# First block's output projection as three f32r products, its tokens and first weights split during the attention, with fused maxima

## The edit

The output projection takes the high parts of weights and tokens times each other, high weights times low tokens, and low weights times high tokens. ScalarE and VectorE make the tokens' parts at fixed steps of the attention, the slabs' parts at its last steps and between the tiles of the projection. The two places of `w_high` lie over the expert places HIGH_SLOTS, so these stand later in the order of the places, and their first load waits for the projection's end. The maximum of each head's scores comes out of the same pass that adds the bias. (Waits on shared semaphores shift accordingly in later stages, and these hunks are left out.)

```diff
@@ -216,6 +226,8 @@
         w_third = alias("w_third", [P, SLAB], 4 * SLAB)
         w_keys = alias("w_keys", [P, 2, SLAB], 2 * SLAB)
         y_high2 = alias("y_high2", [P, DT, S])
+        y_win = alias("y_win", [P, DT // 2, S], HOT_AT)
+        y_high1 = TwoParts(y_high2[:, 0:2, :], ff_split1, y_win[:, 0:2, :], y_win[:, 2:4, :])
         w_tail = alias("w_tail", [P, SLAB], LOW_OD + 5 * S * 2)
         work = sb("work", [P, WORK])
         bank = [ctx.enter_context(nc.psum_tensor(f"bank{i}", [P, S], F32)) for i in range(8)]
...
@@ -578,13 +580,37 @@
             if part:
                 o.then_inc(sem("split_low"), 1)
 
+        def out1_half_act(act, part):
+
+            g = split_slabs[OUT1_SPLIT]
+            at = slice(SLAB // 2 * part, SLAB // 2 * (part + 1))
+            if not part:
+                loaded(act, g)
+                act.wait_ge(*high_before[OUT1_SPLIT])
+            o = act.activation(high_of(OUT1_SPLIT, SLAB)[:, at], slab_view(g)[:, at], ACT.Copy)
+            if part:
+                o.then_inc(sem("split_high"), 1)
+
+        def out1_high_act(act, k):
+
+            if k < DT // 2:
+                act.wait_ge(sem("four_copied"), k + 1)
+            else:
+                act.wait_ge(*WIN_A.out(TT * (k - DT // 2 + 1) - 1))
+            act.activation(y_high1[:, k, :], ymix[:, k, :], ACT.Copy).then_inc(sem("out_high"), 1)
+
+        def out1_low_dve(dve, k):
+
+            dve.wait_ge(sem("out_high"), k + 1)
+            dve.tensor_tensor(h_high[:, k, :], ymix[:, k, :], y_high1[:, k, :].bitcast(F32), ALU.subtract).then_inc(sem("out_low"), 1)
+
         def out2_high_act(act, k):
 
             act.activation(y_high2[:, k, :], ymix[:, k, :], ACT.Copy).then_inc(sem("out_high"), 1)
 
         def out2_low_dve(dve, k):
 
-            dve.wait_ge(sem("out_high"), k + 1)
+            dve.wait_ge(sem("out_high"), DT + k + 1)
             dve.tensor_tensor(h_high[:, k, :], ymix[:, k, :], y_high2[:, k, :].bitcast(F32), ALU.subtract).then_inc(sem("out_low"), 1)
 
         def out3_high_act(act, k):
...
@@ -659,7 +685,7 @@
         X_BANK = (2, 1)
         moe_at.append(MOE_0)
         ring_freed = sorted(range(0, RING, 2), key=lambda n: max(slot_holds[n:n + 2]))
-        moe_slots += [*HIGH_SLOTS, *CONST_SLOTS, *TAIL_SLOTS[2:], *(n + x for n in ring_freed for x in range(2)), *H_SLOTS, *NORM_SLOTS]
+        moe_slots += [*CONST_SLOTS, *TAIL_SLOTS[2:], *(n + x for n in ring_freed for x in range(2)), *HIGH_SLOTS, *H_SLOTS, *NORM_SLOTS]
         moe_w = []
         for m in range(MOE_N):
             v = slab_view(len(slabs)).rearrange("p (k n) -> p k n", k=2)
...
@@ -713,6 +739,7 @@
         ffn_w.append(plan_ffn(1))
 
         IN_SPLIT = split(in_u + in_q + [in_kv], first=[(sem("ada_used"), EARLY - 1 + i) for i in range(2)])
+        OUT1_SPLIT = split(out1_w)
         EV_SPLIT = split([ev_cq, ev_kv] + ev_dq + ev_dk + ev_dv, third=2, first=[(sem("moe_used"), n) for n in high_free])
         OUT2_SPLIT = split_into(ev_out, (3, 4, 5, 2))
         UP_SPLIT, DOWN_SPLIT = [0, 0], [0, 0]
...
@@ -832,7 +859,7 @@
                 return max(u for u, x in enumerate(self.units) if x.kind == kind)
 
         SCORE_BANKS, TURN_BANKS = [[0, 1], [2, 3]], [4, 5]
-        WIN_A = Attention(win_units, HD ** -0.5, s1, [[pt1[:, i, r, :] for r in range(2)] for i in range(2)], [7], 2, None, False)
+        WIN_A = Attention(win_units, HD ** -0.5, s1, [[pt1[:, i, r, :] for r in range(2)] for i in range(2)], [7], 2, None, False, scaled_bias=True)
         EVEN_A = Attention(even_units, None, s2, [[pt2[:, i, r, :] for r in range(2)] for i in range(2)], [6, 7], 2, WIN_A, False, pe_bias=True,
                            first_banks=([4, 5], [6, 7]))
         DIL_A = Attention(dil_units, HD ** -0.5, s3, pt3, [6, 7], 1, EVEN_A, True, scaled_bias=True)
...
@@ -1002,7 +1029,10 @@
                             o.then_inc(sem("att_scores_out"), 1)
                             a0 += w
                         dve.wait_ge(*att.scored(att.segs(u + 1) - att.seg0))
-                        max_there = mark(dve.reduce_max(st_max[:, u % 4, :], st_part if att.scaled_bias else s[:, b, :, 0:a0], AX_X))
+                        if x.lead:
+                            max_there = mark(dve.tensor_tensor(st_max[:, u % 4, :], st_part[:, :, 0], sink_b[:, x.pair::4], ALU.max))
+                        else:
+                            max_there = mark(dve.reduce_max(st_max[:, u % 4, :], st_part if att.scaled_bias else s[:, b, :, 0:a0], AX_X))
                 if 0 <= v < n:
                     dve.wait_ge(sem("att_exp"), 2 * (u0 + v + 1))
                     rec = st_rec[:, v % 4, :]
...
@@ -1047,10 +1077,10 @@
         POST = ["evpost", "fpost0", "odpost"]
         WIDE_STEPS = {"wide_act": {n: ["part", "root"] + ["kept"] * (n in LATE) for n in WIDE},
                       "wide_pe": {n: ["first", "second", "sums"] + ["spread"] * (n not in ("ffn", "fpost1")) for n in WIDE}}
-        moe_square = TwoParts(Area(TOK_AT + TT * D).take(4, S), Area(HOT_AT).take(4, S))
+        moe_square = TwoParts(*(Area(TOK_AT + TT * D + 2 * S * i).take(2, S) for i in range(2)), Area(HOT_AT + DT // 2 * S).take(2, S), square[:, 1:3, :])
         post_square = Area(DT * S).take(DT, S)
         even_square = Area(7 * SLAB).take(DT, S)
-        assert HOT_AT + 4 * S <= MOE_END
+        assert HOT_AT + 6 * S <= MOE_END
 
         def squared(name, k):
             return {"mix": hT, "ffn": moe_square, "evpost": even_square, "fpost0": hT, "fpost1": hT}.get(name, post_square)[:, k, :]
...
@@ -1583,7 +1613,7 @@
             for g in range(MOE_0, MOE_0 + MOE_N, 2):
                 if g - MOE_0 < len(moe_slots) and slot_of(g) == HIGH_SLOTS[0]:
 
-                    sp.wait_ge(sem("in1_done"), len(in1_tiles))
+                    sp.wait_ge(sem("out1_done"), DT)
                 if g - MOE_0 < len(moe_slots) and slot_of(g) == TAIL_SLOTS[2]:
 
                     sp.wait_ge(*WIN_A.out(len(win_units) - 1))
...
@@ -1795,17 +1825,24 @@
                 mm.then_inc(sem("routed"), 1)
 
             for m in range(DT):
-                g, v = out1_w[m // 2]
-                loaded(pe, g)
+                w_hi, w_lo = (x[:, :, P * (m % 2):P * (m % 2) + P] for x in halves(out1_w[m // 2][0]))
+                pe.wait_ge(sem("split_high"), OUT1_SPLIT + m // 2 + 1)
                 if m >= 4:
                     pe.wait_ge(sem("out1_copied"), m - 3)
                 for k in range(DT):
-                    mm = pe.matmul(bank[m % 4][:, :], v[:, k, P * (m % 2):P * (m % 2) + P], ymix[:, k, :], start=(k == 0),
-                                   stop=(k == DT - 1))
-                    if k == 3 and m >= 2:
+                    if m == 0:
+                        pe.wait_ge(sem("out_high"), k + 1)
+                    pe.matmul(bank[m % 4][:, :], w_hi[:, k, :], y_high1[:, k, :], start=(k == 0), stop=False)
+                    if m == 0:
+                        pe.wait_ge(sem("out_low"), k + 1)
+                    pe.matmul(bank[m % 4][:, :], w_hi[:, k, :], h_high[:, k, :], start=False, stop=False)
+                pe.wait_ge(sem("split_low"), OUT1_SPLIT + m // 2 + 1)
+                for k in range(DT):
+                    mm = pe.matmul(bank[m % 4][:, :], w_lo[:, k, :], y_high1[:, k, :], start=False, stop=(k == DT - 1))
+                    if k == 0 and m >= 2:
                         turn_x(m - 2)
                         route(m - 2)
-                    if k == 3 and m == 5:
+                    if k == 0 and m == 5:
                         wide_sum(pe, "ffn", range(4))
                     if k == 5 and m == DT - 1:
                         turn_x(m - 1)
...
@@ -2236,7 +2273,7 @@
             rms_root(act, "qk", NORM_QK, len(NORM_QK) - 1)
             for h in range(N_HEADS):
                 act.wait_ge(sem("bias_flipped"), h + 1)
-                act.activation(bias1[:, h, :], bank[4 + h % 2][:, 0:3 * P], ACT.Copy).then_inc(sem("bias_copied"), 1)
+                act.activation(bias1[:, h, :], bank[4 + h % 2][:, 0:3 * P], ACT.Copy, scale=HD ** 0.5).then_inc(sem("bias_copied"), 1)
             act.wait_ge(sem("pool_cleared"), 1)
             act.wait_ge(sem("chan_done"), 1)
             for c in range(2):
...
@@ -2257,7 +2294,17 @@
                     act.wait_ge(sem("four_copied"), f - 1)
                 act.activation(four_a[:, f % 2, :], bank[2 * (f % 2)][:, 0:SEQ_W], ACT.Identity, bias=col("b_fourier", f))\
                    .then_inc(sem("four_even"), 1)
-            attention_act(act, WIN_A)
+            OUT1_HIGH_AT = {1: 0, 2: 1, 3: 2, 4: 3, 6: 4, 10: 5, 14: 6}
+
+            def out1_act(step):
+                if step in OUT1_HIGH_AT:
+                    out1_high_act(act, OUT1_HIGH_AT[step])
+                if step in (15, 16):
+                    out1_half_act(act, step - 15)
+
+            attention_act(act, WIN_A, out1_act)
+            out1_high_act(act, DT - 1)
+            split_act(act, OUT1_SPLIT + 1)
             ada_rows(1)
             def copy_h(k):
```

(37 more changed lines are left out.)

## The computation

```python
def first_block(...):
    ...
        y_f = fourier_mix(u_f, w_fourier[l], b_fourier[l])
        y_a = windowed_gqa(q, k, v, rel_bias, sink[l])
        mixed = jnp.einsum('bse,ed->bsd', jnp.concatenate([y_f, y_a], axis=-1), w_out[l])
        x = x + g1 * mixed

        h2 = rmsnorm(x, norm_ffn_g[l]) * (1.0 + sc2) + sh2
        x = x + g2 * expert_choice_moe(h2, w_router[l], w_gate[l], w_up[l], w_down[l])

def windowed_gqa(q, k, v, rel_bias, sink):
    ...
        logits = jnp.einsum('bqkrd,bjkd->bkrqj', qb, kb).astype(jnp.float32) * scale + bias
        logits = jnp.where(valid, logits, -jnp.inf)
        m = jnp.maximum(jnp.max(logits, axis=-1, keepdims=True), sink_l)
        p = jnp.exp(logits - m)
        denom = jnp.sum(p, axis=-1, keepdims=True) + jnp.exp(sink_l - m)
```

## Where the time went without the edit

| what | value |
|---|---|
| time before, median of 3 | 2023.17 us (2022.48 to 2024.15) |
| the profiled execution: its time, its span | 2020.68 us, 2018.9 us |
| TensorE busy | 1956.5 us (97%) |
| attention units, 128 to 176 us: busy PE, DVE, ACT | 46.95, 40.63, 33.66 of 48 us |
| projection with what stands between its tiles | 177.2 to 246.0 us |
| L1803, a matmul record, mean (two records a product) | 599 ns, 128 records |
| L1005 maximum over both heads, 128x770 / 128x514, mean | 955 / 688 ns |
| expert slab loads resume (first reused place) | 281.3 us |
| experts' last weight pair landed | 718.1 us |

### Its profile

One profiled execution on the slowest core, in us unless ns is written; L12 is line 12 of the kernel. 1 busy time (PEld: TensorE's weight loads), 2 busy tenths in 40 slices (PEclk: granted clock), 3 DMA queues, 4 the chain that ended last, 5 costly groups with the idle time before them and its releaser, 6 DMA issues.

```text
span 2018.9 us, 23692 instructions
## 1 busy us (share of the span) xinstructions
PE 1956.5 (97%) x9783; PEld 1322.5 (66%) x9783; DVE 913.3 (45%) x1443; ACT 716.6 (35%) x1192; POOL 14.0 (1%) x28
## 2 busy tenths in 40 slices
PE   6999999999999999999999999999998999999999
PEld 4745543333333257767788887887877678888787
DVE  4464132211121145375366666336555356666433
ACT  4364211111111142475443333235443653333323
POOL 1000000000000000000000000000000000000000
PEclk8999999999999999999999999999999999999999
DMA  9458269999999952400333332222212023332211
GB/s 326 139 213 288 82 255 428 427 429 426 429 426 428 428 195 57 146 1 1 84 105 84 105 94 94 92 97 63 84 63 63 13 65 94 102 99 89 103 64 42
DMA packets 167166, 344.40 MB, mean 171 GB/s; under 512 B 19756, under 2 KB 142236, under 8 KB 151572
## 3 DMA queue, kind: packets, MB, share of 16 engines
q1 hardware_dynamic: 165907, 340.91, 45.9%
q0 software_dynamic: 944, 1.91, 0.5%
q10 hardware_dynamic: 208, 0.07, 0.0%
HBM read 340.76 MB, written 2.11 MB: 170 GB/s over the span
## 4 chain that ended last, share of the span: by engine, by line
PE 87%; DMA 7%; DVE 3%; ACT 2%; issue 1%; SPq 0%; DVEq 0%; ACTq 0%
PE bank L2079 22%; PE bank L1323 13%; PE bank L2096 12%; PE bank L1893 10%; PE bank L1912 4%; PE bank L1803 3%; PE bank L1273 2%; PE bank L862 2%; DMA norm_area<-in_w_down 2%; DMA ring<-in_w_up 2%; DMA const<-in_w_up 2%; PE bank L883 2%; PE bank L906 2%; PE bank L1261 2%; DMA ring<-in_w_in 1%; PE bank L1862 1%
## 5 line engine op out<-in xcount | busy, mean ns | idle before, releaser
L557 DVE TENSOR_TENSOR ring_low<-ring,w_high 128x2048 fp32r<-128x2048 f32 (+1 forms) x87 | 198.5, 2282 | 121.2 <-ACT w_high L550 121.1
L2079 PE MATMUL bank<-h_high,ring_low 128*128 128x512 f32 x640 | 249.7, 390 | 0.0
L550 ACT ACTIVATE w_high<-ring 128x2048 fp32r<-128x2048 f32 (+1 forms) x87 | 165.6, 1905 | 218.4 <-PE bank L2079 174.0
L2079 PE MATMUL bank<-low_ff,w_high 128*128 128x512 f32 x608 | 238.3, 392 | 0.0
L2079 PE MATMUL bank<-h_high,w_high 128*128 128x512 f32 x608 | 236.5, 389 | 0.0
L2096 PE MATMUL bank<-ff_split,w_high 128*128 128x512 f32 x704 | 222.1, 395 | 1.6 <-DVE work L2779 1.6
L2096 PEld LDWEIGHTS bank<-ff_split,w_high 128*128 128x128 f32 x704 | 132.0, 188 | 36.0 <-DVE work L2779 2.4
L2096 PE MATMUL bank<-ff_split,ring_low 128*128 128x512 f32 x352 | 138.9, 395 | 0.0
L2079 PEld LDWEIGHTS bank<-h_high,ring_low 128*128 128x128 f32 x640 | 120.3, 188 | 26.5
L2079 PEld LDWEIGHTS bank<-h_high,w_high 128*128 128x128 f32 x608 | 114.1, 188 | 25.2
L2079 PEld LDWEIGHTS bank<-low_ff,w_high 128*128 128x128 f32 x608 | 114.1, 188 | 24.5
(11 more groups left out here) (436 smaller groups left out, 3357.5 us busy)
## 6 DMA issues: line engine op xcount, KB each, us to landing
ring<-in_ffn_w_up SPq DMA_DIRECT2D x88, 512.0 KB, 5.1
ring<-in_w_up SPq DMA_DIRECT2D x16, 2048.0 KB, 23.5
ring<-in_w_down SPq DMA_DIRECT2D x12, 2048.0 KB, 27.1
ring<-in_ffn_w_down SPq DMA_DIRECT2D x22, 1024.0 KB, 4.7
ring<-in_w_ada SPq DMA_DIRECT2D x18, 1024.0 KB, 7.5
moe_high<-in_w_gate SPq DMA_DIRECT2D x8, 2048.0 KB, 23.0
const<-in_w_up SPq DMA_DIRECT2D x8, 2048.0 KB, 22.9
work<-in_w_gate SPq DMA_DIRECT2D x8, 2048.0 KB, 23.3
```

Of the source, the lines that this page charges most:

```text
L550: act.activation(high_of(n, words), slab_view(g)[:, 0:words], ACT.Copy).then_inc(sem("split_high"), 1)
L557: dve.tensor_tensor(ring_low[:, slot_of(g), 0:words], slab_view(g)[:, 0:words], high_of(n, words).bitcast(F32), ALU.subtract).then_inc(sem ...
L2079: mm = pe.matmul(bank[n % 6][:, :], st[k], mv[k], start=(k == 0), stop=(k == len(st) - 1))
```

## Timing with the edit

Change in run time: -0.42%.

The kernel after takes 2014.28 us (median of 6 runs, 2013.24 to 2016.48) against 2022.72 us of the kernel before in the same comparisons: a ratio of 0.9958 with a 95% interval of 0.9947 to 0.9968, or 8.4 us less. The profiled execution took 2014.72 us with a span of 2012.9 us.

What follows compares the result with a forecast made beforehand. The prediction took TensorE to bound the kernel where the change acts. Its terms, 11.6 - 1.5 - 0.5 = 9.6 us off 2023.2, gave 2013.6 us, with a range of 2010.0 to 2018.8 us.

Steps and rivals of the forecast that it cites:

- TensorE bounds the attention and the projection: Attention units and projection: TensorE busy 46.95 of 48 us in the units, and without a gap in the projection.
- 128 float32 records at 0.435 us, 55.7 us, become 192 at 0.230 us, 44.1 us: 11.6 us less: Output projection: 192 f32r products, priced from the second block's projections, replace 128 float32 records, removing 11.6 us.
- 1.5 us lost in the attention's drain: Attention's last units: ScalarE's half slabs and token copies, with VectorE's maxima saving mostly given back, cost 1.5 us.
- At most 0.5 us of wait for the first slab's low part: Projection's start: low part ready about 3.7 us after the last unit, TensorE having 3.7 us of products; wait at most 0.5.
- The late load of two places fits in an idle stretch, and the experts, whose loads bound their end, end earlier by as much as the projection: Experts' weight loads: about 5 us more transfer fits the idle 262 to 280 us; experts' end moves with the projection's.
- Extra work between units might hold each up by about 1 us: Rival, attention: 16 units each held up about 1 us while loads delay resumption, about 2028 us; slower by over 0.2%: 0.05.

## Looking back

### Why the prediction was nearly right, and where its terms were off

The prediction was 2013.6 us (2010.0 to 2018.8); 2014.28 us was measured. The main cause of the 8.4 us is the price of the projection's products on TensorE: with its 192 f32r products replaced by 64 float32 ones and all the rest of the change kept, the kernel took 2024.23 us (1.0006 of before), and with 64 of the f32r products left out it took 2000.08 us. That the forecast missed by only 0.7 us is in part luck: three of its terms were off and cancelled for the most part. The fused maxima alone made 0.9996 of before (0.9987 to 1.0006), the new order of places alone 1.0000 (0.9991 to 1.0010).

- *TensorE bounds the attention and the projection.* Right. With the fused maxima alone VectorE was busy 9 us less in the attention, and this got only 0.5 us shorter.
- *128 float32 records at 0.435 us, 55.7 us, become 192 at 0.230 us, 44.1 us: 11.6 us less.* The mechanism held, the second price was too low. Tiles of the new projection leave 5.68 us for 24 products, 0.237 us each, and the stretch fell by 10.3 us (68.9 to 58.6), which puts the 192 at 45.4 us. The forecast took its price from a run of 72 in another projection (16.54 us, in the kernel before and after alike). The transposes and routing products inside the tiles explain only part of the difference: a tile with them takes 0.17 us more than 24 x 0.230, and the one without them (5.62 us) still 0.11 more. Where these 0.11 us come from stays open. The Trainium skill, FP8 and Floating Point Precision, "TensorE Precision Notes", has true float32 go through the array in four passes and a reduced one that reads float32 at the array's native precision. The trace is near such a ratio of four to one: a float32 product takes 0.87 us here (two records of 0.435), an f32r one 0.237, a factor of 3.7, so that three of them cost 0.71 us.
- *1.5 us lost in the attention's drain.* Mis-sized: the attention grew by 0.6 us (51.5 to 52.1). The half-slab copies of ScalarE do stand on the chain there, as forecast, but the fused maxima, which the prediction thought mostly given back by the token subtractions, were worth 1.0 us: with them undone the attention took 53.1 us. The 0.6 us are a sum of two: the drain lost 1.05 us (5.54 to 6.59) where 1.5 was forecast, and the first units of the attention, where the separate maxima had stood on the chain, got 0.45 us shorter, which the forecast did not have. On VectorE the fused maxima free about 9 us of busy time, and the subtractions take back 2.6 (42.2 before, 32.8 with the maxima alone, 35.5 after).
- *At most 0.5 us of wait for the first slab's low part.* The trace shows none; the low weights' products begin at 183.07 us, straight behind the high ones, 0.4 us after the low part was ready (182.69). That hung on the split between the units: with the token tiles split behind the attention these products began 8.0 us after the last unit in place of 4.3, and the time was 2018.31 us. With 64 of the products left out, where TensorE comes there sooner, a wait of 0.7 us appears.
- *The late load of two places fits in an idle stretch, and the experts, whose loads bound their end, end earlier by as much as the projection.* Right: the projection's end, the first reload and the last weights' wait all moved by 8.3 us, and by 13.7 to 14.4 us more where 64 of the projection's products were left out. From the first reload to the end of the last weights' wait it is 436.8 us before and after, with transfers at 425 GB/s throughout, so the start of the reloading sets its end. The 34.25 us that the chain gives for the last pair are its time from issue to landing; TensorE itself waited 1.3 us for it, and about as long for each of several pairs before it.
- *Extra work between units might hold each up by about 1 us.* It did not: with the token tiles split behind the attention instead, the units took the same time (51.8 us from the first scores to the last unit's copy in both traces), and the kernel was 3 to 4 us slower.

The terms as measured are 10.3 - 0.6 = 9.7 us, where the forecast had 9.6: an error of 1.3 us in the products' price met errors of 0.9 and 0.5 us on the other side. The medians give 8.4 us, with an interval of 6.5 to 10.7 (0.9968 and 0.9947 of 2022.72 us), so the rest is not resolved. Spells of a lower clock, told in the last section, are of that size in one execution.

### What to carry to other kernels

A stage that TensorE bounds in float32 gets faster by three f32r products in place of one float32 product when both parts of both operands can be made beside it: here 0.87 us became 0.71 us per product of 128 x 128 x 512, and the splits had to be laid into the engines' gaps of the stage ahead, or 3 to 4 us of a gain of 8.4 were lost. Do not take the price of a product from one clean run alone: it was 0.230 us there, 0.234 in a plain tile of this projection and 0.237 in the tiles with other work inside, which over 192 products is 1.3 us. And where a stage behind is bound by loads, look for what starts them: here the reloading waits for the first place to be used and then takes 436.5 to 436.8 us to the last weights in all four kernels compared (before, after, with float32 products, with 64 products left out), so it moves with the work ahead, whole.

### What was not expected of the hardware

TensorE's clock was at times lower behind the same wait, and at times not. In each kernel TensorE, busy until then, waits 2.4 us for a slab's low part, to about 91 us, and 24 products follow, ahead of all that the change touches. The 24 products on the chain and a window of the kernel before, and then the same of the kernel after, with TensorE's wait ahead of it (us, times, longest):

```profile
90.84 5.85 PE bank L1323 x24
...
89.00:96.00 7.00, 5.16 (x22) 4.22 (x23) 5.80 (x3) 0.42 (x1) 0.00 (x0) 1.00 0.33 131
```

```profile
PE bank L1353 <- DVE ring_low L559: 2.4, 1, 2.4
...
90.70 7.40 PE bank L1353 x24
...
89.00:96.00 7.00, 5.30 (x16) 4.22 (x17) 5.66 (x3) 0.28 (x1) 0.00 (x0) 0.76 0.32 130
```

At a granted clock of 1.00 (2.4 GHz) the 24 products took 5.85 us, and with part of the stretch at 1.2 GHz, 0.76 in the mean, 7.40 us; this makes the 1.4 us by which the kernel after comes late to its attention. In the kernel after the clock fell only 1.5 us into these products: they began 0.23 us apart, and 0.43 from 92.6 to 95.5 us. The kernel with only the new order of places, whose code up to there is that of before, has 0.76 too. Of the eight kernels profiled, four have 1.00 and four 0.76, each after a wait of 2.4 us, so the difference goes with the execution and not with the edit. In the kernel after, two such spells near 1360 and 1546 us (0.72 over 6 us and 0.57 over 4 us, where the kernel before has 1.00) add 0.8 and 1.5 us. With the three spells the 9.7 us that attention and projection gained come down to the 6.0 us by which the spans of the two profiles differ. The profiled execution of the kernel before (2020.68 us) lies below its median (2022.72), the other does not (2014.72 and 2014.28); how many such spells the executions at the medians have is not shown, nor what makes the clock fall in one execution and not in the next.

The Trainium skill, TensorE: Matmul & The Clock Gate, "Part 1: The HAM clock gate", says that how many matmuls run slow at the start of a kernel varies between runs of the same kernel. These traces show such a variation inside the kernel too, worth 1.4 us at one place. A comparison of two traces is best made from milestone to milestone, with such spells taken off, before it is held against the medians.
